# Two-block transformer kernel: gates of the even layer as three products of rounded parts

**Profiler page.** One profiled execution on the slowest core, in us unless ns is written; L12 is line 12 of the kernel. 1 busy time (PEld: TensorE's weight loads), 2 busy tenths in 40 slices (PEclk: granted clock), 3 DMA queues, 4 the chain that ended last, 5 costly groups with the idle time before them and its releaser, 6 DMA issues.

```text
span 2740.4 us, 35953 instructions
## 1 busy us (share of the span) xinstructions
PE 2703.0 (99%) x13142; PEld 2168.1 (79%) x13142; DVE 1321.3 (48%) x1599; ACT 711.6 (26%) x1235; POOL 1633.0 (60%) x949
## 2 busy tenths in 40 slices
PE   9999999999999999999999999999999999999999
PEld 6777777877888888867888888788888766888887
DVE  7888824574432461176440433642244777543242
ACT  4433423343200110284210113310011476211010
POOL 4566755524665666603665666566666798566565
PEclk9999999999999999999999999999999999999999
DMA  5322332202332333201332332433232100233232
GB/s 180 101 92 92 92 92 85 85 24 72 98 115 77 97 95 92 94 8 47 92 114 80 98 101 91 128 95 115 77 107 86 53 1 2 85 100 115 77 97 87
DMA packets 62028, 235.58 MB, mean 86 GB/s; under 512 B 6880, under 2 KB 7008, under 8 KB 61792
## 3 DMA queue, kind: packets, MB, share of 16 engines
q1 hardware_dynamic: 61920, 234.14, 27.3%
HBM read 232.02 MB, written 2.10 MB: 85 GB/s over the span
## 4 chain that ended last, share of the span: by engine, by line
PE 83%; DVE 5%; POOL 4%; PEld 3%; ACT 2%; issue 1%; DVEq 1%; PEldq 0%; DMA 0%; POOLq 0%; ACTq 0%; SPq 0%
PE ps L364 24%; PE ps L366 23%; PE ps L365 23%; POOL arena L2443 3%; PE ps L388 1%; PE ps L382 1%; PE ps L383 1%; PE ps L1041 1%; PEld ps L708 1%; PEld ps L709 1%; PEld ps L710 1%; PE ps L660 1%; PE ps L1025 1%; DVE arena L2285 0%; DVE lo L246 0%
## 5 line engine op out<-in xcount | busy, mean ns | idle before, releaser
L334 POOL TENSOR_TENSOR w_lo<-ring,w_hi 128x1024 fp32r<-128x1024 f32 (+2 forms) x382 | 992.8, 2599 | 56.5 <-issue 3.1
L332 POOL CAST w_hi<-ring 128x1024 fp32r<-128x1024 f32 (+2 forms) x382 | 435.9, 1141 | 906.4 <-PE ps L366 721.7
L364 PE MATMUL ps<-hi,w_hi 128*128 128x512 f32 x2064 | 810.6, 393 | 4.8 <-POOL w_lo L334 2.1
L365 PE MATMUL ps<-lo,w_hi 128*128 128x512 f32 x2064 | 803.9, 389 | 0.0
L366 PE MATMUL ps<-hi,w_lo 128*128 128x512 f32 x2064 | 803.8, 389 | 0.0
L364 PEld LDWEIGHTS ps<-hi,w_hi 128*128 128x128 f32 x2064 | 387.7, 188 | 90.7 <-POOL w_lo L334 3.4
L365 PEld LDWEIGHTS ps<-lo,w_hi 128*128 128x128 f32 x2064 | 387.9, 188 | 82.8 <-issue 2.9
L366 PEld LDWEIGHTS ps<-hi,w_lo 128*128 128x128 f32 x2064 | 387.8, 188 | 81.2
L364 PE MATMUL ps<-hid_hi,w_hi 128*128 128x512 f32 x704 | 274.4, 390 | 0.0
L365 PE MATMUL ps<-hid_lo,w_hi 128*128 128x512 f32 x704 | 274.0, 389 | 0.0
L366 PE MATMUL ps<-hid_hi,w_lo 128*128 128x512 f32 x704 | 273.9, 389 | 0.0
(11 more groups left out here) (364 smaller groups left out, 3327.8 us busy)
## 6 DMA issues: line engine op xcount, KB each, us to landing
ring<-in_ffn_in SPq DMA_DIRECT2D x176, 512.0 KB, 3.6
ring<-in_even_in SPq DMA_DIRECT2D x48, 512.0 KB, 4.4
ring<-in_ffn_out SPq DMA_DIRECT2D x32, 768.0 KB, 4.2
ring<-in_ffn_out SPq DMA_DIRECT2D x32, 640.0 KB, 3.9
ring<-in_even_out SPq DMA_DIRECT2D x16, 512.0 KB, 3.6
ring<-in_sb_qk SPq DMA_DIRECT2D x12, 512.0 KB, 3.6
ring<-in_odd_v SPq DMA_DIRECT2D x8, 512.0 KB, 3.6
ring<-in_odd_r SPq DMA_DIRECT2D x8, 512.0 KB, 3.6
```

The source lines that it names most:

```text
L332: nc.gpsimd.tensor_copy(high[:, j % 2, 0:cols], ring[:, j, 0:cols])
L334: nc.gpsimd.tensor_tensor(low[:, j % 2, 0:cols], ring[:, j, 0:cols], high[:, j % 2, 0:cols].bitcast(F32), ALU.subtract).then_inc(sem["w_re ...
L364: nc.tensor.matmul(bank, w_hi[:, j % 2, w], x_hi[:, k, :], start=(k == 0), stop=False)
L365: nc.tensor.matmul(bank, w_hi[:, j % 2, w], x_lo[:, k, :], start=False, stop=False)
```

**Old kernel.**

| what | us |
|---|---|
| median of 3 runs (lowest, highest) | 2742.25 (2740.37, 2742.67) |
| the profiled execution, its own time | 2742.16 |
| span of the profiled execution | 2740.4 |
| TensorE busy, whole span | 2703.0 (99%) |
| VectorE busy, whole span | 1321.3 (48%) |
| VectorE busy from 53.0 to 89.5 | 33.82 of 36.50 |
| VectorE busy from 162.5 to 199.0 | 29.06 of 36.50 |
| TensorE busy from 162.5 to 199.0 | 36.50 of 36.50 |
| granted TensorE clock from 90 to 95, from 95 to 100, from 100 to 105 | 0.79, 0.87, 1.00 |

**Reference program.**

```python
def rg_lru(u, gate_w, gate_b, lam, reverse):
    uh = uf.reshape(bsz, seq, RG_HEADS, RG_HEAD_DIM)            # 8 heads of 128
    gates = jax.nn.sigmoid(
        jnp.einsum('bshi,ghij->gbshj', uh, gate_w) + gate_b)    # 2 gates, 128x128 per head
    r, i = gates
    log_a = -RG_C * r * jax.nn.softplus(-lam)
    a = jnp.exp(log_a)
    b = jnp.sqrt(-jnp.expm1(2.0 * log_a)) * (i * uf)
    ...                                                         # scan h = a*h + b

def even_layer(...):
    proj = rmsnorm(x, norm_pre) @ w_in                          # 1024 -> 6 x 1024
    xa, za, xb, gb, gc, zb = jnp.split(proj, ...)
    ua = centred_dwconv(xa, conv_w, 2) + conv_b
    ya = rg_lru(ua, ..., False) + rg_lru(ua, ..., True)
    ya = ya * jax.nn.silu(za)
    yb = gb * centred_dwconv(gc * xb, sc_w, 1) * jax.nn.silu(zb)
    y = jnp.concatenate([ya, yb], axis=-1) @ w_out
    ...
```

**Modification.** ScalarE rounds the gate weights of the next channel into `gw_hi` and VectorE subtracts that from `gw` in place (`gw_lo`). `ua` gets the same split, `ua_hi` by ScalarE and `ua_lo` by VectorE, in the channel itself. Each of the four gate products becomes three fp32r matmuls.

```diff
+        gw_hi = [at(f"gw_hi_{jj}", 4 * P, start, F32R) for jj, start in enumerate((ARENA_AT + r.at, place["root"]))]
+        gw_lo = tiled("gw_lo", 2, GATE_COLS, ARENA_AT + 16 * T, F32R)
+        ua_hi = at("ua_hi", T, place["acc"], F32R)
+        ua_lo = at("ua_lo", T, place["ring"] + 3 * SLOT + 8 * P, F32R)
...
             def even_gates(i, jj):
-                pe.wait_ge(sem["ua_ready"], 2 * i + (jj + 1))
+                pe.wait_ge(sem["gates_split"], 2 * i + (jj + 1))
                 pe.wait_ge(sem["gates_read"], 2 * i + (jj + 1))
-                pe.wait_ge(gate_landed[jj], 16 * i + 16)
+                pe.wait_ge(sem["ua_low"], 2 * i + (jj + 1))
                 for g in range(4):
-                    mm = nc.tensor.matmul(ps[:, 4 + g, :], gw[:, jj, g * P:(g + 1) * P], ua[:, jj, :],
-                                          start=True, stop=True)
+                    w = slice(g * P, (g + 1) * P)
+                    nc.tensor.matmul(ps[:, 4 + g, :], gw_hi[jj][:, w], ua_hi[:, :], start=True, stop=False)
+                    nc.tensor.matmul(ps[:, 4 + g, :], gw_lo[:, jj, w], ua_hi[:, :], start=False, stop=False)
+                    mm = nc.tensor.matmul(ps[:, 4 + g, :], gw_hi[jj][:, w], ua_lo[:, :], start=False, stop=True)
                 mm.then_inc(sem["gates_done"], 1)
...
+            def gates_high_act(i, jj):
+                act.wait_ge(gate_landed[jj], 16 * i + 16)
+                nc.scalar.activation(gw_hi[jj][:, :], gw[:, jj, 0:4 * P], ACT.Copy).then_inc(sem["gates_high"], 1)
...
             def even_act(i, jj, c=None):
...
                     nc.scalar.activation(dst, ps[:, s % RING, :], func).then_inc(sem["even_moved"], 1)
+                    if n == (1 if c == 0 else 4):
+                        act.wait_ge(sem["ua_ready"], 2 * i + (jj + 1))
+                        nc.scalar.activation(ua_hi[:, :], ua[:, jj, :], ACT.Copy).then_inc(sem["ua_high"], 1)
...
                 if c == RG_HEADS - 1:
...
+                else:
+                    gates_high_act(i + jj, 1 - jj)
...
+            gates_high_act(0, 0)
             for jj in range(2):
                 even_act(0, jj, jj)
...
             def even_dve(i, jj, c=None):
...
+                def ua_lower():
+                    dve.wait_ge(sem["ua_high"], 2 * i + (jj + 1))
+                    V.tensor_tensor(ua_lo[:, :], ua[:, jj, :], ua_hi[:, :].bitcast(F32), ALU.subtract).then_inc(sem["ua_low"], 1)
+
+                def gates_lower(i, jj):
+                    dve.wait_ge(sem["gates_high"], 2 * i + (jj + 1))
+                    V.tensor_tensor(gw_lo[:, jj, 0:4 * P], gw[:, jj, 0:4 * P], gw_hi[jj][:, :].bitcast(F32), ALU.subtract)\
+                        .then_inc(sem["gates_split"], 1)
...
                 op.then_inc(sem["ua_ready"], 1)
+                if c in (0, RG_HEADS - 1):
+                    dve.drain()
+                    ua_lower()
                 if c == 0:
+                    gates_lower(0, 0)
                     scale_plain(2)
...
                 V.tensor_tensor(u_pad[:, 1:1 + T], gc_s[:, jj, :], xb_s[:, jj, :], ALU.mult)
                 dve.drain()
+                if c not in (0, RG_HEADS - 1):
+                    ua_lower()
...
                 if last:
                     op.then_inc(sem["yb_done"], 1)
+                if not last:
+                    gates_lower(i + jj, 1 - jj)
                 dve.wait_ge(sem["decay_ready"], 2 * i + (jj + 1))
```

More of the change, by code:

```diff
@@ L77 @@
 const_landed consts_landed out_stored slots_used split_begun w_ready w_cast
-masks_zero log_ready nsp_ready plain_high plain_low plain_scaled even_scaled even_high even_low
+masks_zero ua_high ua_low gates_high gates_split log_ready nsp_ready plain_high plain_low plain_scaled even_scaled even_high even_low
 even_moved ua_ready gates_done gates_read decay_ready factor_ready root_b_ready even_channel_done y_high y_low y_done yb_done
@@ L427, in build @@
         lt = r.tiles(6, 16)
+        r.at = (r.at + P - 1) // P * P
+        gw_hi = [at(f"gw_hi_{jj}", 4 * P, start, F32R) for jj, start in enumerate((ARENA_AT + r.at, place["root"]))]
+        r.take(4 * P)
+        gw_lo = tiled("gw_lo", 2, GATE_COLS, ARENA_AT + 16 * T, F32R)
+        ua_hi = at("ua_hi", T, place["acc"], F32R)
+        ua_lo = at("ua_lo", T, place["ring"] + 3 * SLOT + 8 * P, F32R)
         even_tmp = [ps[:, 4 + d, :] for d in range(2)]
```

**After the run.** Change in run time: +0.15%.

The change made the kernel a little slower: 2745.42 us (median of 22 runs, 2742.23 to 2746.69) against 2741.31 (22 runs, 2739.77 to 2742.92). The ratio is 1.0015, with a 95% interval from 1.0009 to 1.0020, so the loss of some 4 us is small but clear of the noise.

A forecast was written before the change was run, and what follows sets the result against it. The prediction took TensorE to bound the kernel where the change acts; +4.5 us (first channel), -4.3 (six channels' saving) and +1 (last channel) gave about +1 us, hence 2743 us, range 2737 to 2749.5.

The forecast's parts named there:

- one gain against two losses: Whole kernel: six channels' saving of 4.3 us against 4.5 us lost in the first channel and 1 in the last.
- The price of the gates: TensorE, steady channels: four float32 products cost 3.43 us, twelve fp32r matmuls 2.72, so each channel gives back 0.71 us.
- What of it arrives: Eight channels give 5.7 us at most; channels one and two only lengthen a wait, leaving six channels' 4.3 us.
- The first channel: VectorE has no slack; three subtractions and the `ua_hi` wait delay the third channel's weights 3 to 6 us, say 4.5.
- The clock: TensorE, after the longer start wait: clock may stay below full speed somewhat longer than before; no size given.
- The last channel: Convolution ended just at the gates' start, so the split of `ua` costs TensorE about 1 us there.
- The sum: Whole kernel: +4.5 - 4.3 + 1, about +1 us.
- The side work: Steady channels: VectorE's two added subtractions, each 0.68 to 2.9 us, fit; PE may wait a few tenths for `ua_lo`.

The follow-up runs named there:

- the saving alone: Kernel before with each gate matmul replaced by three fp32r matmuls on tiles already there, no new ScalarE or VectorE work: 2738.52 us, ratio 0.9989.
- another kernel with the same start: Changed kernel with only the last channel's gates as plain float32 matmuls again, without the new work for them: 2743.55 us, ratio 1.0010.
- the side work alone: Changed kernel with all new ScalarE and VectorE work and waits, but each gate one plain float32 matmul of the rounded parts: 2747.26 us, ratio 1.0020.

**Why the prediction was right in its size, and where its steps were off.**

The prediction was 2743 us with no change that matters; the measured time is 2745.42, 0.15% above before. It took the change for a trade of one gain against two losses, and that holds: the replaced matmuls alone save 2.4 us, the new work of ScalarE and VectorE alone costs 6.3, and together they cost 4.1. The measured time lies inside the range of 2737 to 2749.5 also because that range is three times as wide as the change that was measured.

The main cause of the slowdown is the start of the layer. In the first channel the two subtractions that make `ua_lo` and `gw_lo` stand on VectorE in front of the normalisation of x. With these two moved behind it and nothing taken away, the kernel took 2740.50 us: a ratio of 0.9998 (0.9989 to 1.0008) to the kernel before beside it, where the change as it is has 1.0015 (1.0009 to 1.0020). In us that is 0.7 below against 4.1 above. In the changed kernel VectorE waits there 0.70 us for ScalarE, and the `gw_lo` subtraction takes 2.88 us instead of 0.69 while GpSimd subtracts tiles of its own. TensorE then waits 2.5 us for the normalised x and 5.9 us (1.1 before) for a move of ScalarE, and begins again at half the clock.

**The price of the gates.** That four float32 gate products cost 3.43 us and twelve fp32r ones 2.72 was right to within 0.05 us: they take 2.77.

**What of it arrives.** The prediction let 4.3 us through, the saving of six channels. In the changed kernel the four channels from the third one's gates to the seventh's gave 2.6 us, close to the 2.8 forecast for them. Behind those gates nothing of the forecast 1.4 arrived, since TensorE waited 0.9 us for split weights, then 1.90 for `ua_lo`. How much of the saving arrives hangs on that wait for the split, which the prediction followed only at the start. With the first two channels put back as before, three of four channels lasted 36.2 us as before; with the two subtractions moved, one of four did; with the saving alone, none. The split has little to spare: in the fourth channel of the kernel before it ended at 164.63 us and TensorE needed it at about 165.4; in the changed kernel it ended at 166.79 and TensorE began at 166.96. It comes earlier when the gates are shorter (38.2 us after the gates two channels back, against 38.8), since it follows them by way of ScalarE, VectorE and the load, so the margin shrinks by less than the saving. What makes it late in single channels is not shown.

**The first channel.** The prediction said that VectorE has no slack there and put the cost at 3 to 6 us, say 4.5, as a longer wait for the third channel's weights. VectorE's delay and its size were right: those weights were split 5.5 us later than before, counted from the first norm's matmul, and the third channel's gates came 4.8 us late (3.5 in the profile of another kernel with the same start). The step that failed is the place of the wait. It is in the second channel, where TensorE waits 5.9 us for ScalarE's moves, which stand in ScalarE's order behind the first channel's root; for the third channel's weights it then doesn't wait at all. ScalarE's order was not followed. That the size came out near all the same is in part luck: VectorE's delay reached TensorE by both paths, and they ended 1.1 us apart.

**The clock.** It was named as a possible addition of some unknown size. It is about 2 us after the wait at 80 us, about as much as the kernel before lost after its own wait at 91 us, and 1.7 us more in the last channel, where the prediction had none.

**The last channel.** The prediction put the wait for the split of `ua` at about 1 us. The wait is there, but it is 1.90 us, and the gate matmuls behind it take 4.43 us in place of 2.77 at the lower clock. With that channel's gates as before the kernel takes 1.5 us less by the medians, which the runs do not resolve, and 1.9 less by the traces.

**The sum.** It gave about +1 and the measurement +4.1. The profiled executions, counted from the first norm to the second, show where the rest lies: the start cost 4.8 us (forecast 4.5), the four steady channels gave 2.6 (forecast 2.8), and from the seventh channel's gates on the change cost 1.6 us (3.8 together) where the forecast has a gain of 0.4 (a wait of 1 less two channels' saving). So the term that was most mis-sized is the end: the last channel's wait, the clock behind it, and the saving that was still booked there. The side work was forecast to cost nothing in the steady channels, where it raised VectorE's busy time from 29.06 to 33.37 us of each 36.5. With float32 gates that was measured (no wait of TensorE between 100 and 300 us); with the short gates it may have cost part of the saving.

**What to carry to other kernels.**

When work is moved from the engine that bounds a loop to helpers, look at the loop's first pass and last pass by themselves: here the helpers' new work cost little in the passes between, and in the first it cost more than all of them gained. In a start-up where every engine is behind, the place of an operation in its queue can be worth more than the operation: follow it not only to who waits for its result but to what else the waiting engine has standing behind that wait. And before a saving per pass is multiplied by the number of passes, measure the margin of the second-latest input (here the split weights, about 0.7 us before the change and 0.2 after it), and ask whether that input moves forward with the saving.

**What the runs showed of the hardware.**

A VectorE subtraction of two SBUF tiles of 128x512 took 0.68 us when GpSimd was idle (`ua_lo` at 52.62 us of the kernel with the moved subtractions) and 2.88 us when it began 0.3 us after GpSimd's 2.65 us subtraction had; it ended 0.5 us after that one's end. In the steady channels the two new subtractions take 0.69 and 1.12 us on average, but VectorE's busy time rose by 4.3 us in 36.5, since operations that were there before became longer on balance: those of the second convolution (line 1798 before, 1831 after) went from 1.02 to 1.92 us each. That they now meet GpSimd more often is likely and was not measured. The Trainium skill, in "SBUF — State Buffer", section "Who interferes with whom", says that a VectorE instruction with two SBUF inputs contends with a GpSimd instruction that reads SBUF, and that the one that comes second is blocked; the two durations here agree with it.

TensorE's clock behaved in two ways after idle times of like length. After 5.9 us without matmuls it began again at half the clock, for about nine matmuls of the changed kernel. After 3.1 us, in the kernel with the moved subtractions, it stayed at 1.00; after 3.0 us at the same place, in the kernel with the side work alone, it was 0.62 from 80 to 84 us. The kernel before fell to half for a few matmuls some 1.5 us after a wait of only 2.1 us had ended, and the kernel with the first two channels as before, with a wait of 1.2 us at the same place, did not. So a short stop's price can't be told from its length: it was the stop alone in one execution and about 2 us more in another. The Trainium skill, in "TensorE: Matmul & The Clock Gate", section "What's actually happening", says that the clock is gated by how busy TensorE has been recently, between two levels; the half and full clock behind the stops here agree with it.
